# Own-token products inside the rounds of x, SSM inputs evicted by VectorE with the bias, angles doubled on GpSimd

**Profiler page.** The page is one execution under the profiler, slowest core; times in us unless marked ns, Lnnn a source line. Parts: engine busy times, 40 slices in busy tenths (PEclk is TensorE's granted clock), DMA queues, the critical chain, the costliest instruction groups (busy, mean ns, idle before and its releaser), DMA issues.

```text
span 603.1 us, 11829 instructions; the slowest of 8 cores (599.4 to 603.1 us)
## 1 busy us (share of the span) xinstructions
PE 586.9 (97%) x4907; PEld 552.3 (92%) x4907; DVE 333.7 (55%) x907; ACT 208.0 (34%) x423; POOL 91.3 (15%) x159
## 2 busy tenths in 40 slices
PE   6999999999999999999999999999999999999994
PEld 6989988799999999988789899999998999999994
DVE  1889993364875676032561634633613177445894
ACT  3728303221222111233453545132424253114670
POOL 3300000000053465502222340000100000000000
PEclk8999999999999999999999999999999999999998
DMA  7803203020011324399996864999774999998101
GB/s 211 257 28 117 73 5 135 1 71 1 20 52 72 106 75 145 106 297 325 335 330 203 275 218 142 295 337 343 280 245 133 335 339 305 296 298 291 66 1 36
DMA packets 19610, 108.56 MB, mean 180 GB/s; under 512 B 3346, under 2 KB 4914, under 8 KB 8420
## 3 DMA queue, kind: packets, MB, share of 16 engines
q1 hardware_dynamic: 15408, 97.01, 47.6%
q0 software_dynamic: 3568, 10.73, 6.3%
q10 hardware_dynamic: 580, 0.06, 0.1%
HBM read 107.23 MB, written 0.56 MB: 179 GB/s over the span
## 4 chain that ended last, share of the span: by engine, by line
PE 91%; DVE 3%; DMA 2%; ACT 2%; SPq 1%; issue 1%; DVEq 0%
PE PS L520 31%; PE PS L600 17%; PE PS L608 13%; PE PS L1672 8%; PE PS L1183 5%; PE PS L537 2%; PE PS L795 2%; PE PS L809 2%; DMA RAW<-in_w_slots 2%; PE PS L642 1%; PE PS L857 1%; PE PS L583 1%; PE PS L679 1%; SPq L1283 1%; PE PS L692 1%; PE PS L861 1%
## 5 line engine op out<-in xcount | busy, mean ns | idle before, releaser
L600 PE MATMUL PS<-WH,XH 128*128 128x256 f32 x280 | 80.3, 287 | 0.0
L520 PE MATMUL PS<-XF,RAW 128*128 128x130 f32 (+1 forms) x704 | 79.0, 275 | 0.0
L520 PEld LDWEIGHTS PS<-XF,RAW 128*128 128x128 f32 x704 | 78.9, 191 | 0.0
L600 PE MATMUL PS<-WL,XH 128*128 128x256 f32 x280 | 78.6, 281 | 0.0
L600 PE MATMUL PS<-WH,XL 128*128 128x256 f32 x280 | 78.5, 281 | 0.0
L520 PE MATMUL PS<-XRES,RAW 128*128 128x130 f32 x512 | 60.0, 276 | 0.0
L520 PEld LDWEIGHTS PS<-XRES,RAW 128*128 128x128 f32 x512 | 58.3, 190 | 1.2 <-issue 1.0
L600 PEld LDWEIGHTS PS<-WH,XH 128*128 128x128 f32 x280 | 52.7, 188 | 2.3 <-ACT VC L621 0.4
L600 PEld LDWEIGHTS PS<-WL,XH 128*128 128x128 f32 x280 | 52.8, 188 | 0.0
L600 PEld LDWEIGHTS PS<-WH,XL 128*128 128x128 f32 x280 | 52.7, 188 | 0.0
L608 PE MATMUL PS<-XH,WH 128*128 128x512 f32 (+1 forms) x128 | 46.6, 364 | 0.0
(11 more groups left out here) (385 smaller groups left out, 1250.0 us busy)
## 6 DMA issues: line engine op xcount, KB each, us to landing
RAW<-in_w_slots SPq DMA_DIRECT2D x87, 1024.0 KB, 6.8
XRAW<-in_xT SPq DMA_DIRECT2D x8, 513.0 KB, 8.0
MB<-cum_scratch POOLq DMA_DIRECT2D x8, 512.0 KB, 15.3
MB<-in_rel POOLq DMA_DIRECT2D x8, 320.0 KB, 6.3
RAW<-in_w_slots SPq DMA_DIRECT2D x8, 128.0 KB, 10.8
MRAW<-in_memT POOLq DMA_DIRECT2D x1, 1024.0 KB, 16.9
XRES<-in_x_own POOLq DMA_DIRECT2D x1, 520.0 KB, 5.0
GROW<-in_g_row POOLq DMA_DIRECT2D x1, 512.0 KB, 7.8
```

The lines of the kernel that those rows point to most:

```text
L520: mm = pe.matmul(dst[:, f, t], w[:, c0:c0 + P], x[:, k, t], start=(k == 0), stop=(k == nk - 1))
L600: mm = pe.matmul(dst[:, 0:256], x_[:, k, p0:p0 + P], w_(q)[:, w], start=(k == 0 and x_ is xh and w_ is wh), stop=(k == KD - 1 and x_ is xl ...
```

**Timings so far.**

| | before |
|---|---|
| time of the kernel, 3 runs | 604.3, 625.31, 625.43 us |
| the profiled execution | 604.85 us |
| its span | 603.1 us |
| spans of the eight cores | 599.4 to 603.1 us |
| TensorE busy | 586.9 us (97%) |
| VectorE, ScalarE, GpSimd busy | 333.7, 208.0, 91.3 us |
| granted TensorE clock, 10 to 20 us / 20 to 180 us | 0.83 / 1.00 |
| TensorE in the chain that ended last | 91% |

**Computes.**

```python
z = x @ w_in + b_in                       # float32; su is 512 columns of it, ff is 8
cum = cumsum(log_sigmoid(ff))             # forget logits
ar = exp(lr * dt) * cos(li * dt)          # ai with sin; 32 groups of 64 states
bbr = gr * br - gi * bi                   # bbi likewise
xr = einsum('bsgc,gpc->bsgp', su, bbr)    # xi with bbi
h[t] = a * h[t-1] + x[t]                  # complex; here by tables of powers of a
y = Re(C h) + d * su
```

**Change tried.** The products of the own tokens run inside the rounds of x, unsplit, some rounds late. Slot 1 of the weights is loaded piece by piece with x, as slot 0 is. The two bias products of each block are gone: VectorE evicts each block of SSM inputs as `bias * valid + psum`. GpSimd doubles the angles. The forget logits come last before the second half. TensorE's warm-up has 20 products instead of 12.

```diff
+OWN_ROUND = {0: (0,), 2: (1, 2), 4: (3, 4), 6: (5, 6)}
+FF_BANK = 0
@@ block_bank
-    return (j - OUTER) % 4 if j < SU_BLOCKS else j % 3
+    if j < U1:
+        return 6 if j < U1 - 1 else 7
+    return 1 + (j - U1) % 4 if j < SU_BLOCKS else j % 3
@@ TensorE
+        def pe_own(pe, k):
+            pe.wait_ge(xraw[k], 48)
+            for f in range(4):
+                w = raw_piece(2 * (f // 2) + k // 4)
+                c0 = k % 4 * 256 + f % 2 * P
+                col = block_col(OWN0 + f)
+                mm = pe.matmul(bank(block_bank(OWN0 + f))[:, col:col + OWN], w[:, c0:c0 + P],
+                               XRAW[:, k * NX + PRIOR:(k + 1) * NX], start=(k == 0 and f in (0, 3)),
+                               stop=(k == KD - 1 and f >= 2))
...
         def pe_first(pe):
-            for _ in range(12):
+            for _ in range(20):
                 pe.matmul(bank(7)[:, 0:P], ONES[:, :], ONES[:, :], start=True, stop=True)
             for k in range(KD):
+                for own in OWN_ROUND.get(k, ()):
+                    pe_own(pe, own)
                 for x_, w_, done in ((xh, wh, x_hi), (xh, wl, w0_lo), (xl, wh, x_lo)):
...
-            pe.wait_ge(sub_hi, 2)
-            pe.wait_ge(sub_lo, 1)
-            for j in range(OUTER):
-                pe_su_bias(pe, j)
+            pe_own(pe, KD - 1)
             pe.wait_ge(wff_ready, 1)
-            pe.wait_ge(xraw[KD - 1], 32)
+            pe.wait_ge(u_free, 1)
...
@@ pe_block
-            pe.wait_ge(blk_free, bank_before(j) + 1)
+            pe.wait_ge(*freed(bank_before(j)))
...
-            if kind == "u":
-                pe_su_bias(pe, j)
@@ VectorE
+        def dve_u_block(dve, j):
+            _, _, a, b = BLOCKS[j]
+            c = slice(256 * a, 256 * a + 256)
+            dve.wait_ge(blk_done, U1 if j == OUTER - 1 else j + 1)
+            dve.scalar_tensor_tensor(utok[:, b, c], SUBB[:, c], VCOL[:, b:b + 1], bank(block_bank(j))[:, 0:256],
+                                     ALU.mult, ALU.add).then_inc(u_free, 1)
...
-                elif k == 6:
-                    doubled(1)
-            for q in range(2, RING):
-                split_lo(dve, q)
-            doubled(2)
...
-            for m in range(3, 8):
-                doubled(m)
+                    split_lo(dve, 2)
+            dve.wait_ge(sub_loaded, 32)
+            dve_u_block(dve, 0)
+            split_lo(dve, 3)
+            for j in range(1, OUTER):
+                dve_u_block(dve, j)
...
+            for j in range(U1, U1 + 2):
+                dve_u_block(dve, j)
             forget_sums()
+            for j in range(U1 + 2, U1 + 4):
+                dve_u_block(dve, j)
+            for q in range(RING, RING + 2):
+                split_lo(dve, q)
+            dve_u_block(dve, U1 + 4)
+            dve.wait_ge(cum_out, 16)
+            dve.wait_ge(blk_done, U1)
+            phases()
+            table_rows()
@@ phases
+                dve.wait_ge(doubled, DOUBLED_STEPS)
                 for m in range(8):
+                    if m == 4:
+                        for j in range(U1 + 5, SU_BLOCKS):
+                            dve_u_block(dve, j)
+                    elif m == 6:
+                        for q in range(RING + 2, RING + 4):
+                            split_lo(dve, q)
@@ SyncE, loads
             for k in range(KD):
                 sp_.dma_start(XRAW[:, k * NX:(k + 1) * NX], xT[k]).then_inc(xraw[k], 16)
                 c0 = k * 256
-                sp_.dma_start(RAWS[HOME[0]][:, c0:c0 + 256], w_slots[0][:, c0:c0 + 256]).then_inc(xraw[k], 16)
-            sp_.wait_ge(xraw[X_AHEAD], 32)
-            for n in range(1, N_SLOTS):
+                for n in range(2):
+                    sp_.dma_start(RAWS[HOME[n]][:, c0:c0 + 256], w_slots[n][:, c0:c0 + 256]).then_inc(xraw[k], 16)
+            for n in range(2, N_SLOTS):
                 load(n)
@@ GpSimd
-            for rows_ in (VROWR, SUBH, SUBL):
-                pool.memset(rows_[:, :].bitcast(F32), 0.0).then_inc(bias_clear, 1)
...
+            pool.dma_start(SUBB[:, :], su_bias.partition_broadcast(P)).then_inc(sub_loaded, 16)
+            pool.dma_start(VCOL[:, :], valid_u.rearrange("o (n p) -> p (o n)", p=P)).then_inc(sub_loaded, 16)
             for dst, src in small:
                 pool.dma_start(dst, src).then_inc(params, 16)
+            pool.wait_ge(su, STEP_STEP)
+            for m in range(1, 8):
+                c, s = E(0, m - 1), E(1, m - 1)
+                TT(dt(0), c, c, ALU.mult)
+                TT(dt(1), s, s, ALU.mult)
+                step(TT(dt(2), c, s, ALU.mult))
+                TT(E(0, m), dt(0), dt(1), ALU.subtract)
+                step(TT(E(1, m), dt(2), dt(2), ALU.add))
+                TT(dt(0), E(0, m), E(0, m), ALU.mult)
+                step(TT(dt(1), E(1, m), E(1, m), ALU.mult))
+                step(TT(dt(0), dt(0), dt(1), ALU.add))
+                step(TS(dt(0), dt(0), -0.5, 1.5, ALU.mult, ALU.add))
+                TT(E(0, m), E(0, m), dt(0), ALU.mult)
+                step(TT(E(1, m), E(1, m), dt(0), ALU.mult))
             pool.wait_ge(blk_done, U1)
+            pool.wait_ge(ff_done, 1)
             pool.dma_start(VK8[0:8, :], valid_k).then_inc(vk_loaded, 16)
@@ ScalarE
             for k in range(KD):
-                act.wait_ge(xraw[k], 32)
+                act.wait_ge(xraw[k], 48)
...
-            for j in range(OWN0):
-                act_block(act, j)
...
```

More of the change, by code:

```diff
@@ L171 @@
 N_BLOCKS = len(BLOCKS)
-SPLIT_AFTER = {FIRST.get(_s + 1, N_BLOCKS) - 1: _s for _s in range(1, NA)}
-SPLIT_AFTER[U1 + 2] = 0
+SPLIT_AFTER = {FIRST.get(_s + 1, N_BLOCKS) - 1: _s for _s in range(2, NA)}
 def block_bank(j):
@@ L178, in block_bank, with block_col, u_blocks @@
         return j if j < OUTER - 1 else 7
-    return (j - OUTER) % 4 if j < SU_BLOCKS else j % 3
+    if j < U1:
+        return 6 if j < U1 - 1 else 7
+    return 1 + (j - U1) % 4 if j < SU_BLOCKS else j % 3
+def block_col(j):
+    f = j - OWN0
+    return 0 if not 0 <= f < 4 else 256 if f == 3 else OWN * f
+def u_blocks(j):
+    return sum(kind == "u" for _, kind, _, _ in BLOCKS[:j])
 def bank_before(j):
@@ L219 @@
 N_SMALL = 11
-EXP_STEP, SIN_STEP = 3, 14
+EXP_STEP, SIN_STEP, STEP_STEP = 3, 14, 21
 X_AHEAD = 5
+DOUBLED_STEPS = 7 * 6
 HW = P // PAIRS
@@ L296, in hybrid_layer @@
         VK8 = at("VK8", 120.5, S)
-        VROW, SUB = at("VROW", 203.25, PRIOR), at("SUB", 191.25, HALF)
-        VROWR, SUBH, SUBL = at("VROWR", 161, PRIOR, F32R), at("SUBH", 193.25, HALF, F32R), at("SUBL", 164.5, HALF, F32R)
+        SUBB, VCOL, DT_ = at("SUBB", 161, HALF), at("VCOL", 163, NPB), at("DT", 163.125, 3 * ST)
         BACKN = at("BACKN", 167, P)
@@ L370, in loads_before @@
         def loads_before(n):
-            return sum(HOME[k] == HOME[n] for k in range(1, n + 1))
+            return sum(HOME[k] == HOME[n] for k in range(2, n + 1))
         def raw_piece(q):
@@ L379, in hybrid_layer @@
         params, wff_loaded, sub_loaded = sem("params_loaded"), sem("ff_weights_loaded"), sem("su_bias_loaded")
-        sub_hi, sub_lo = sem("su_bias_hi"), sem("su_bias_lo")
+        u_free, doubled = sem("prior_inputs_copied"), sem("angle_doubled")
         xraw = [sem(f"x_loaded{k}") for k in range(KD)]
@@ L384, in hybrid_layer @@
         w0_hi, w0_lo, w_hi, w_lo = sem("w_first_hi"), sem("w_first_lo"), sem("w_hi"), sem("w_lo")
-        rates, bias_clear = sem("rates_loaded"), sem("bias_rows_cleared")
+        rates = sem("rates_loaded")
         pair_done, pr_act, pr_dve = sem("pair_done"), sem("pair_emptied_by_act"), sem("pair_emptied_by_dve")
@@ L436, in split_hi @@
             n, h = divmod(q, 2)
-            if h == 0:
+            if n == 1:
+                act.wait_ge(xraw[4 * h + 3], 48)
+            elif h == 0:
                 act.wait_ge(raw[HOME[n]], 16 * loads_before(n))
@@ L540, in pe_unscaled_pair, with freed @@
             mm.then_inc(pair_done, 1)
[L542 to L548, removed]
+        def freed(j):
+            if BLOCKS[j][1] == "u":
+                return u_free, u_blocks(j + 1)
+            return blk_free, j + 1 - u_blocks(j + 1)
+        def pe_own(pe, k):
[7 more added lines that the diff above has]
+                               stop=(k == KD - 1 and f >= 2))
+                if k == KD - 1:
+                    mm.then_inc(blk_done, 1)
         def pe_first(pe):
             pe.wait_ge(wff_clear, 1)
-            for _ in range(12):
+            for _ in range(20):
                 pe.matmul(bank(7)[:, 0:P], ONES[:, :], ONES[:, :], start=True, stop=True)
             for k in range(KD):
+                for own in OWN_ROUND.get(k, ()):
+                    pe_own(pe, own)
                 for x_, w_, done in ((xh, wh, x_hi), (xh, wl, w0_lo), (xl, wh, x_lo)):
@@ L558, in pe_first @@
                     for b in range(OUTER):
-                        pe.matmul(bank(block_bank(b))[:, 0:256], x_[:, k, P * b:P * b + P], w0_slice(w_, k),
-                                  start=(k == 0 and x_ is xh and w_ is wh), stop=False)
```

(127 more changed lines are left out.)

**Estimate beforehand.** TensorE, busy 97% of the span, was taken to bound the kernel. From 604.3 us, 5.8 us (1.8 + 1.7 + 2.3) came off and 1.5 us of new wait was added: 600.0 us, range 596 to 622.

**Effect.** Change in run time: +0.81%.

The changed kernel took 609.88 us in the median of four executions (609.49, 609.85, 609.92 and 687.99). An execution is longer where cores had a lower granted clock (cores 4 to 7 had 0.82 to 0.84 in the one of 687.99 us and about 0.95 on the first of the two chips of the experiments, and before took 604.3, 605.36, 625.31 and 625.43 us), so the ratio is taken between those at the upper level, and for that chip the median span of cores 0 to 3 is given beside the time. The ratio is 1.0081, with a 95% interval of 1.006 to 1.0101: 0.8% slower, inside two per cent but clear of noise, and not the way that was forecast. The profiled execution has a span of 607.7 us on core 3, where before had 603.1 us on core 2.

A forecast was written before the change was run, and what follows sets the result against it.

The forecast's parts named there:

- The bias products: SSM inputs on TensorE: removing them saves 1.76 us in the first half and about 1.7 us in the second.
- 1.8 was forecast: First stretch on TensorE: the saving from removing the seven pairs of bias products, given as 1.76 us.
- Own-token products in the slack of the rounds of x: Rounds of x on TensorE: 7.2 us of products only moved, paying off by the rounds' slack, about 2.3 us.
- more warm-up: Slow first round of x (1.66 us for seven products, after an idle gap): holds most slack, and more warm-up helps.
- Loading slot 1 with x costs little: Loads during the rounds of x: little cost, since the same bytes moved before in nearly the same stretch.
- A wait of 1.5 us at the tables of powers: SSM tables: TensorE asks near 88, VectorE's tables come near 89 or 90; 1.5 us of new wait given back.
- a count of products, 94.1 us: SSM tables before the change: TensorE asks at 94.1 us, VectorE finishes at 93.65, so there is no room.
- The price of an eviction: VectorE, SSM inputs: fourteen added evictions at an estimated 0.45 us each, 6.3 us.
- ready at 89 or 90 us: VectorE's SSM tables after the change, with small steps removed, evictions added and some 3 us idle before the first.
- the credit of 10 us to VectorE: VectorE ahead of the tables: it loses 60 small steps at 0.17 us, about 10 us.
- way to slower: GpSimd's 77 doubling steps need 37 us, hold back the key mask, delay tables 15 us: 613 us; slower, chance 0.03.

**Why the prediction was wrong.**

The forecast was 600.0 us against 604.3; the kernel took 609.88, with a ratio of 1.0081 to the comparable runs of before.

**The main cause: the doublings of the angles take too long on GpSimd, and two transfers stand behind them.** On the profiled core they ran from 35.9 to 62.4 us. Only then did GpSimd issue the mask of the keys. VectorE waited 5.5 us for it, TensorE 5.3 us for an eviction behind it, and after this gap TensorE's granted clock was 0.50 until about 72 us, the lower of its two levels (1.2 GHz of 2.4). From the start of the second half of the SSM inputs to the turning of the B matrices this core took 27.9 us; with the doublings cut from 77 operations to 35 every core took 20.0 us, so gap and clock together cost 7.9 us (6.7 to 9.3 on the eight cores). With the doublings cut the kernel came to 0.9929 of before (interval 0.9903 to 0.9955), where the change as it is came to 1.0065 on the same chip, about 8 us more. That edit alone turned the sign. TensorE: Matmul & The Clock Gate of the Trainium skill, Part 1, has the array's clock pass either half or all of the pulses of 2.4 GHz, by how busy the array was; the windows of 0.50 after the gap and of 1.00 before it agree.

**The bias products (3.5 us for taking them out): right.** From the start of the second half to the B matrices before takes 21.7 us and the kernel with the doublings cut 20.0, so 1.7 us there. The second half itself starts 1.5 us earlier (median of the cores), and 2.2 us earlier with the own-token products put back behind the rounds, where 1.8 was forecast.

**Own-token products in the slack of the rounds of x (2.3 us): wrong, about zero.** With these products put back behind the rounds, and slot 1 of the weights loaded behind the sixth round, the second half started at 41.4 us in the median; with the move it was 42.1 in the changed kernel, and 41.0 and 41.6 in two variants of it on the chip where the products were put back. The forecast took as slack the 23.3 us of the rounds less 21.0. On that core the first round alone took 4.6 us, where the next six took 2.5 to 2.9. The clock was 0.50 in it on all eight cores, and the forecast counted on more warm-up. With the change the clock stayed at 1.00 there on six of the eight cores, but no time came of it: the own-token products and the wait for the third transfer of the first round now stand ahead of the split products, which began at 8.6 us before and at 10.4 with the move (medians), and on five cores TensorE then waited 1.2 to 2.6 us for a high part from ScalarE. A gap is only worth filling with work whose inputs come before the gap ends.

**"Loading slot 1 with x costs little": wrong, by way of GpSimd.** Its small loads wait for the sixth round of x, which came later: they began at 26.6 us in the median, against 20.7 with slot 1 behind. The doublings stand behind these 13 loads, which take 7.6 us to issue, so the doublings start late as well as taking long. With the move undone, and all else as in the change, the kernel took 621.93 us beside 623.78 of before, 0.3% faster. The products and the load were put back together, so their shares are not known apart.

**A wait of 1.5 us at the tables of powers: it did not come.** In the changed kernel TensorE waited for an eviction and not for the tables, which were ready 2.1 to 3.5 us before they were turned. The forecast set VectorE's row against a count of products, 94.1 us, and saw no room. The trace of before has the tables turned at 96.5 us on that core, 2.9 us after they were ready at 93.65:

```profile
96.51 0.71 PE L1606 MATMUL PS<-IDN,TT 128*128 128x128 f32 x5
```

The price of an eviction (0.45 us) was right: 0.47 us in the mean. The tables were forecast to be ready at 89 or 90 us. They were ready at 97.8 on the profiled core, and with the doublings cut at 89.6 in the median, 1.0 to 1.2 us ahead of their turning: VectorE's own work was counted well, and what it has to wait for was left out.

**The step that failed** is the credit of 10 us to VectorE for work moved to GpSimd, without a line in the sum for when GpSimd would be done: the term for new waits was 1.5 us, at the tables, and the wait for the eviction with the slow clock behind it measured 7.9. The forecast had this as its way to slower (mask behind the doublings, 0.48 us for each operation, end near 70, tables 15 us late, 613 us), but left it out of the sum. The mechanism was the one that occurred. Its sizes were 26.5 us instead of 37, an end at 62.4 instead of 70, and 609.9 us.

**No single transfer was to blame.** With the mask moved to SyncE's queue, the wait moved to the store of the forget sums (4.9 us of VectorE, 3.8 of TensorE) and the kernel stayed at 1.005 of before. With both moved it came to 0.9968 (interval 0.9951 to 0.9985), and VectorE waited 2.1 us for the last doubling itself. So the chain of sixth round, small loads, doublings and two transfers was shortened at its start (0.997), its middle (0.9929) and its end (0.9968), and each time the kernel was faster than before; shortening the doublings gave most. Nor was it wrong to take them off VectorE: with the doublings back there, behind the evictions that it had newly got, the kernel took 631.28 us beside 623.78, 1.2% slower. One rival remedy was not tried: to put VectorE's next evictions ahead of its use of the mask, so that TensorE gets its banks without it.

**Why the doublings took so long.** An undisturbed doubling took 2.8 us on GpSimd after the change, and 1.67 us on VectorE before; seven would be 19.3 us on GpSimd. The rows show the first operation of one doubling and the operation that follows its last, on GpSimd after the change and on VectorE before:

```profile
42.71 0.21 POOL L1360 TENSOR_TENSOR DT<-PRM 128x16 f32<-128x16 f32 x1
...
45.47 0.21 POOL L1360 TENSOR_TENSOR DT<-PRM 128x16 f32<-128x16 f32 x1
```

```profile
48.90 0.19 DVE L1774 TENSOR_TENSOR SP<-PRM 128x16 f32<-128x16 f32 x1
...
50.58 0.17 DVE L1812 TENSOR_SCALAR BC<-BC 128x8 f32<-128x8 f32 x1
```

The rest of the 26.5 is operations that stretched beside one of VectorE, mostly with two operands in SBUF: one ran from 57.37 for 2.29 us where its kind took 0.23, exactly beside VectorE's 2.28 us of cumulative sum, and another took 1.19 us beside a split of 1.22. With the mask moved to SyncE, VectorE no longer stood still behind its sums, and on seven cores one operation of GpSimd took 4.1 to 4.3 us beside VectorE's next evictions and splits: the same doublings took about 31 us. On the eighth core GpSimd was done before that stretch, its doublings took 26.5 us, and TensorE did not wait for the tables. SBUF — State Buffer of the Trainium skill, in "SBUF: two separate sides", calls the pair of ports that the two engines share "an exclusive lock, not a bandwidth split", and names operations of VectorE with two inputs in SBUF; the two pairs with their equal lengths agree. Without the 7.2 us of stretching the mask would by estimate have been issued near 55.4 and been there near 58, ahead of the 59.6 at which VectorE began to wait. That the stretching was needed for the loss is thus an estimate and not shown: no run takes the contention away by itself.

**What to carry to other kernels.**

Work moved off a busy engine must be given an end time on the engine that takes it: its start (what stands ahead in its row), its own price there, and every transfer that the row issues behind it. Price small operations by a row of their own size with their waits, and add what the other engine's long operations do to them. A load that joins an early round delays everything that waits for that round's number, also on engines that never touch the data.

**What the runs showed of the hardware.**

- Eleven operations of 128x16 with six waits took 2.8 us on GpSimd alone, and 3.8 to 4.4 us on average beside a busy VectorE (26.5 and 31 us for seven). Where VectorE no longer waited for the mask, one GpSimd operation of 0.22 us took 4.28 us, so taking that wait from VectorE gave back part of its gain.
- A gap of 5.3 us on TensorE was followed by a granted clock of 0.50 for over 5 us, at a price of 2.6 us (7.9 us in all less the gap). On the eight cores gaps of 4.7 to 6.7 us cost another 1.6 to 2.6 us in this way. Waits of 0.9 to 1.9 us for the tables, with both transfers on SyncE, left the clock at 1.00.
- The 13 small loads on GpSimd took 7.6 us to issue (28.31 to 35.88), most of them 0.54 us each, the first two 0.70 and 1.00.
